# The chunk inverse of a two-way recurrent scan: the last doubling level applied instead of formed

### What does this kernel compute?

```python
def wkv_scan(s0, r, w, k, v, a, b, reverse):
    def step(s, inp):
        r_t, w_t, k_t, v_t, a_t, b_t = inp
        sa = jnp.einsum('bhvk,bhk->bhv', s, a_t)
        s = s * w_t[:, :, None, :] + sa[..., :, None] * b_t[:, :, None, :] + v_t[..., :, None] * k_t[:, :, None, :]
        return s, jnp.einsum('bhvk,bhk->bhv', s, r_t)
    xs = tuple(jnp.moveaxis(z, 1, 0) for z in (r, w, k, v, a, b))
    s, y = lax.scan(step, s0, xs, reverse=reverse)
    return jnp.moveaxis(y, 0, 1), s
```

### What was edited?

The last level (32 to 64 tokens) no longer forms the inverse: its product with the selected blocks is kept as a matrix, and the factored inverse is applied to r0 in two steps, first the y of the level before (`apply_inverse`), then the last factor (`apply_last`), with a copy by ScalarE between them. The turn and the join of the last level and their two copies go; r0 is computed where that join stood, into another bank. In the other levels only the columns that a level adds are computed, so `z` and `join` take two heads in one product (64x128 and 128x64 tiles), w is block-diagonal over the two heads, with zeros written once at the start, and ScalarE writes the new columns into y in place. The masks are reordered to the new columns and lose those of level 0. The copy of the chunk's end moves from VectorE to ScalarE.

```diff
@@ buffers
-            v.w = sb(nc, ctx, f"w{q}", [P, 2, HP, C])
+            v.w = sb(nc, ctx, f"w{q}", [P, 2, HP, 2, HC])
+            last = sb(nc, ctx, f"w_last{q}", [P, (2 * HP + 1) * C])
...
@@ gpsimd, at the start
+            for v in group:
+                pool.memset(v.w[:, :, :, :, :], 0.0)
+                for e in range(2):
+                    kept = slice((1 - e) * HC, (2 - e) * HC)
+                    ins = pool.tensor_copy(v.last[:, e, :, kept], eye[:, :, kept].to_broadcast([P, HP, HC]))
+            ins.then_inc(zeroed, 1)
+            pool.wait_ge(zeroed, 2)
             pool.wait_ge(halved, 1)
...
@@ scalar
             def inverse(s, l):
                 v = group[s % 2]
                 act.wait_ge(pe_done[s % 2], at("pe", s, f"d{l}"))
-                for i in range(2):
-                    ins = act.activation(v.y[:, i::2, :], heads(v.Q[i][:, 0:W]), ACT.Copy)
+                for d in range(2):
+                    ins = act.activation(new_columns(v.y[HALVES[d], :, :], l, d),
+                                         v.Q[1][HALVES[d], 0:W].rearrange("p (n b m) -> p n b m", n=NH, m=LEVELS[l]), ACT.Copy)
...
+            def take_v(s):
+                v = group[s % 2]
+                act.wait_ge(pe_done[s % 2], at("pe", s, "v"))
+                act.activation(v.t[:, :, :, :].rearrange("p j d c -> p d j c"), v.bothP.rearrange("p d (j c) -> p d j c", c=C),
+                               ACT.Copy).then_inc(act_done[s % 2], 1)
...
+            def chunk_end(s):
+                v = group[s % 2]
+                act.wait_ge(exp_done[s % 2], th(s))
+                for d in range(2):
+                    ins = act.activation(v.end[s // 2 % 2][HALVES[d], :], v.gx[HALVES[d], :, 0 if d else C - 1], ACT.Copy)
+                ins.then_inc(ends_ok[s % 2], 1)
...
             for h in TURNS:
+                if inside(h - 1):
+                    take_r0(h - 1)
                 if inside(h + 2):
                     decay_rate(h + 2)
                 if inside(h):
                     turned(h, 1)
                 if inside(h - 1):
-                    take_r0(h - 1)
+                    take_v(h - 1)
...
                     copy_a(h)
-                    turned(h, LAST)
                 if inside(h + 1):
                     end_columns(h + 1, 3)
-                if inside(h):
-                    inverse(h, LAST)
...
@@ vector
             def level(s, l):
                 v = group[s % 2]
-                lev = g.c(f"lev{LEVELS[l]}i").unsqueeze(1).to_broadcast([P, HP, C])
+                lev = g.c(f"lev{LEVELS[l]}").rearrange("p (e t) -> p e t", e=2).unsqueeze(2).to_broadcast([P, 2, HP, HC])
                 dve.wait_ge(pe_done[s % 2], at("pe", s, f"z{l}"))
-                for i in range(2):
-                    ins = dve.tensor_tensor(v.w[:, i], heads(v.P[i][:, 0:W]), lev, ALU.mult)
+                for par in range(2):
+                    dst = v.last_new[HALVES[par]] if l == LAST else v.w[HALVES[par], :, :, par]
+                    src = v.bothP[HALVES[par]].rearrange("p e (j i t) -> p e j i t", j=HP, i=2)[:, :, :, par]
+                    ins = dve.tensor_tensor(dst, src, lev[HALVES[par]], ALU.mult)
...
@@ tensor
-            def solve(s):
+            def apply_inverse(s):
                 v = group[s % 2]
                 pe.wait_ge(act_done[s % 2], at("act", s, "r0"))
-                for n in range(NH):
+                pe.wait_ge(dve_done[s % 2], at("dve", s, f"w{LAST}"))
+                for j in range(HP):
+                    for par in range(2):
+                        for d in range(2):
+                            mm = pe.matmul(v.P[d][HALVES[par], j * C:(j + 1) * C], v.y[HALVES[d], 2 * j + par], v.r0[HALVES[d], 2 * j + par],
+                                           start=True, stop=True)
+                mm.then_inc(pe_done[s % 2], 1)
+
+            def apply_last(s):
+                v = group[s % 2]
+                pe.wait_ge(act_done[s % 2], at("act", s, "v"))
+                for j in range(HP):
                     for d in range(2):
-                        mm = pe.matmul(v.B[1][HALVES[d], n * C:(n + 1) * C], v.y[HALVES[d], n], v.r0[HALVES[d], n], start=True, stop=True)
+                        for par in range(2):
+                            mm = pe.matmul(v.P[par][HALVES[d], j * C:(j + 1) * C], v.last[HALVES[par], 1 - d, j], v.t[HALVES[par], j, d],
+                                           start=True, stop=True)
                 mm.then_inc(pe_done[s % 2], 1)
...
@@ tensor, z
                 for j in range(HP):
-                    for par in range(2):
-                        for d in range(2):
-                            mm = pe.matmul(v.P[d][HALVES[par], j * C:(j + 1) * C], v.ai[HALVES[d], 2 * j + par], v.y[HALVES[d], 2 * j + par],
-                                           start=True, stop=True)
+                    for d in range(2):
+                        pair = slice(2 * j, 2 * j + 2)
+                        mm = pe.matmul(v.P[1 - d][:, j * C:(j + 1) * C], v.ai[HALVES[d], pair].rearrange("p n t -> p (n t)"),
+                                       new_columns(v.y[HALVES[d], pair, :], l, d), start=True, stop=True)
...
@@ tensor, join
                 for j in range(HP):
                     for d in range(2):
-                        for par in range(2):
-                            mm = pe.matmul(v.Q[par][HALVES[d], j * C:(j + 1) * C], v.t[HALVES[par], j, d], v.w[HALVES[par], d, j],
-                                           start=True, stop=True)
+                        mm = pe.matmul(v.Q[1][HALVES[d], j * C:(j + 1) * C], v.t[:, j, d], v.w[:, 1 - d, j].rearrange("p i t -> p (i t)"),
+                                       start=True, stop=True)
...
             for h in TURNS:
                 if inside(h):
                     z(h, 1)
                     turned(h, 1)
                 if inside(h - 1):
-                    r0(h - 1)
+                    apply_inverse(h - 1)
                 if inside(h):
                     join(h, 1)
                 if inside(h - 1):
-                    solve(h - 1)
+                    apply_last(h - 1)
...
                 if inside(h):
                     z(h, LAST)
-                    turned(h, LAST)
                 if inside(h + 3):
                     logits(h + 3)
                 if inside(h):
-                    join(h, LAST)
+                    r0(h)
```

More of the change, by code:

```diff
@@ L60, in _constants @@
     }
-    for m in LEVELS:
-        between = (q // (2 * m) == t // (2 * m)) & (q // m != t // m)
-        parts[f"lev{m}i"] = between | (q == t)
+    for m in LEVELS[1:]:
+        x = t % (C // 2)
+        to = x // m * 2 * m + t // (C // 2) * m + x % m
+        between = (q // (2 * m) == to // (2 * m)) & (q // m != to // m)
+        parts[f"lev{m}"] = between | (q == to)
     parts["eps"] = np.full((P, 1), EPS)
@@ L647, in phase_wkv @@
     W = HP * C
+    HC = C // 2
     names = {
-        "pe": ["g0", "g1", "g2", "g3"] + [f"{k}{l}" for l in LV for k in "ztd"] + ["r0", "u", "s"],
+        "pe": ["g0", "g1", "g2", "g3"] + [f"{k}{l}" for l in LV[:-1] for k in "ztd"] + [f"z{LAST}", "r0", "v", "u", "s"],
         "dve": ["g0", "g1", "g2", "g3"] + [f"w{l}" for l in LV] + ["s"],
-        "act": ["e0", "e1", "e2", "e3"] + [f"{k}{l}" for l in LV[:-1] for k in "ty"] + ["a", f"t{LAST}", f"y{LAST}", "r0", "u"],
+        "act": ["e0", "e1", "e2", "e3"] + [f"{k}{l}" for l in LV[:-1] for k in "ty"] + ["a", "r0", "v", "u"],
         "pool": ["key", "end", "b", "ai", "y0a", "y0"],
@@ L671, in inside, with new_columns @@
         return 0 <= s < NS
+    def new_columns(ap, l, d):
+        return ap.rearrange("p n (b i m) -> p n b i m", i=2, m=LEVELS[l])[:, :, :, 1 - d]
     HALVES = (slice(0, C), slice(C, P))
@@ L693, in phase_wkv @@
             v.t = sb(nc, ctx, f"t{q}", [P, HP, 2, C])
-            v.w = sb(nc, ctx, f"w{q}", [P, 2, HP, C])
+            v.w = sb(nc, ctx, f"w{q}", [P, 2, HP, 2, HC])
+            last = sb(nc, ctx, f"w_last{q}", [P, (2 * HP + 1) * C])
+            v.last = last[:, 0:2 * W].rearrange("p (e j t) -> p e j t", e=2, j=HP)
+            v.last_new = last[:, :].rearrange("p (e x) -> p e x", e=2)[:, :, 0:W].rearrange("p e (j t) -> p e j t", j=HP)[:, :, :, 0:HC]
             v.B = [g.ps[4 * q + i] for i in range(4)]
             v.P, v.Q = v.B[0:2], v.B[2:4]
+            v.bothP = g.wide_ps[:, 4 * q * 512:(4 * q + 2) * 512].rearrange("p (b n) -> p b n", b=2)[:, :, 0:W]
             group.append(v)
@@ L756, in _ @@
             step = Chain(pool, chain_p)
+            eye = g.c("eye").unsqueeze(1)
             for d in range(2):
@@ L760, in _ @@
             pool.wait_ge(zeroed, 1)
+            for v in group:
[5 more added lines that the diff above has]
+            pool.wait_ge(zeroed, 2)
             pool.wait_ge(halved, 1)
-            eye = g.c("eye").unsqueeze(1)
             def fade(s):
@@ L851, in take_r0 @@
                 act.wait_ge(pe_done[s % 2], at("pe", s, "r0"))
```

(33 more changed lines are left out.)

### What does the profiler show before the change?

One profiled execution on the slowest core, in us unless ns is written; L12 is line 12 of the kernel. 1 busy time (PEld: TensorE's weight loads), 2 busy tenths in 40 slices (PEclk: granted clock), 3 DMA queues, 4 the chain that ended last, 5 costly groups with the idle time before them and its releaser, 6 DMA issues. The chain is left out here.

```text
span 2312.9 us, 51142 instructions
## 1 busy us (share of the span) xinstructions
PE 2078.9 (90%) x21502; PEld 1653.5 (71%) x21502; DVE 1562.6 (68%) x2308; ACT 1243.9 (54%) x2319; POOL 654.8 (28%) x463
## 2 busy tenths in 40 slices
PE   4999998699999988991899999999859999999989
PEld 3788886577888843780788888888747778866667
DVE  4566664788888746326799999999766846556531
ACT  5422222476666664432688888888545434357530
POOL 0000020565666500115022322323034455400011
PEclk9999999799999999995899999999979999999999
DMA  8222260222333148426699999999645364240032
GB/s 289 57 69 74 66 163 20 62 61 61 72 72 72 45 165 303 145 110 237 241 356 395 386 394 393 385 388 387 245 152 162 110 216 119 85 132 2 3 113 79
DMA packets 163504, 398.04 MB, mean 172 GB/s; under 512 B 13630, under 2 KB 57036, under 8 KB 163276
## 3 DMA queue, kind: packets, MB, share of 16 engines
q1 hardware_dynamic: 148780, 346.51, 42.5%
q0 software_dynamic: 12096, 44.05, 6.9%
q10 hardware_dynamic: 2400, 4.21, 0.5%
HBM read 347.01 MB, written 46.14 MB: 170 GB/s over the span
## 5 line engine op out<-in xcount | busy, mean ns | idle before, releaser
L1958 DVE TENSOR_TENSOR exp_w_lo<-mixT,exp_w_hi 128x2048 fp32r<-128x2048 f32 x124 | 278.8, 2284 | 21.4 <-ACT exp_w_hi L1915 21.3
L1915 ACT ACTIVATE exp_w_hi<-mixT 128x1024 fp32r<-128x1024 f32 x256 | 255.0, 1053 | 53.3 <-PE banks L1877 36.0
L2171 POOL TENSOR_TENSOR w_lo<-mixT,w_hi 128x512 fp32r<-128x512 f32 (+1 forms) x108 | 145.7, 1370 | 167.0 <-ACT w_hi L2247 164.3
L1877 PE MATMUL banks<-exp_w_hi,xsT_lo 128*128 128x512 f32 x512 | 160.8, 396 | 5.7 <-DVE xsT_lo L1962 5.7
L1877 PE MATMUL banks<-exp_w_lo,xsT_hi 128*128 128x512 f32 x512 | 158.8, 392 | 0.0
L1877 PE MATMUL banks<-exp_w_hi,xsT_hi 128*128 128x512 f32 x512 | 158.5, 391 | 0.0
L1845 POOL DMA_INDIRECT moe_rows<-exp_out,idxT x16 | 25.2, 1574 | 436.7 <-DVE exp_out L2017 436.7
L2229 PE MATMUL banks<-w_hi,h_lo 128*128 128x512 f32 (+1 forms) x320 | 123.6, 386 | 7.8 <-POOL w_lo L2171 5.3
L2229 PE MATMUL banks<-w_hi,h_hi 128*128 128x512 f32 (+1 forms) x320 | 120.7, 377 | 0.0
L2229 PE MATMUL banks<-w_lo,h_hi 128*128 128x512 f32 (+1 forms) x320 | 120.5, 377 | 0.0
L1830 POOL DMA_INDIRECT xs<-xn_rows,idxT x16 | 116.0, 7251 | 14.5 <-DVE idxT L1989 5.9
(11 more groups left out here) (395 smaller groups left out, 5764.9 us busy)
## 6 DMA issues: line engine op xcount, KB each, us to landing
mixT<-in_exp_w_up_dram SPq DMA_DIRECT2D x62, 1024.0 KB, 10.2
mixT<-in_exp_w_gate_dram SPq DMA_DIRECT2D x34, 1024.0 KB, 9.0
mixT<-in_exp_w_down_dram SPq DMA_DIRECT2D x32, 1024.0 KB, 9.6
mixT<-in_w_in_dram SPq DMA_DIRECT2D x96, 256.0 KB, 2.8
ada_w_second<-in_ada_w_dram SPq DMA_DIRECT2D x16, 1024.0 KB, 9.6
kaT<-in_exp_w_down_dram SPq DMA_DIRECT2D x16, 1024.0 KB, 7.0
exp_w<-in_exp_w_down_dram SPq DMA_DIRECT2D x16, 1024.0 KB, 7.5
kaT<-in_exp_w_gate_dram SPq DMA_DIRECT2D x15, 1024.0 KB, 10.7
```

Source lines behind the costliest of these rows:

```text
L1877: mm = pe.matmul(g.ps[bank + q][:, :], lhs[:, kk, :], wide[:, k, q * 512:(q + 1) * 512], start=(kk == 0 and p == 0), stop=(kk == KT - 1 an ...
L1915: last = act.activation(wh[:, n % RH, k, :], w[n % RING][:, k, :], ACT.Copy)
L1958: dve.tensor_tensor(wl[:, n % RH, :, :], w[n % RING], wh[:, n % RH, :, :], ALU.subtract).then_inc(lo_ok, 1)
L2171: pool.tensor_tensor(wl[:, q % SR, 0:width(q)], w[:, q % WR, 0:width(q)], wh[:, q % SR, 0:width(q)], ALU.subtract).then_inc(w_lo, 1)
```

### How long did it take before?

| | |
|---|---|
| time, median of 3 (range) | 2315.76 us (2314.75 to 2321.91) |
| profiled execution: time, span | 2314.78, 2312.9 us |
| busy over the span: TensorE | 2078.9 us (90%), 21502 matmuls |
| VectorE | 1562.6 us (68%) |
| ScalarE | 1243.9 us (54%) |
| GpSimd | 654.8 us (28%) |
| 600 to 650 us, inside the scan: TensorE, VectorE, ScalarE, GpSimd | 48.45, 42.90, 33.34, 33.52 us of 50.00 |

### What was predicted before the run?

TensorE, busy nearly without a gap in twenty scan rounds and tied into a ring with ScalarE, was the limit. Savings of 0.75 us x 20 = 15 us against 3.5 us at the start gave -11.5 us: 2304 us, range 2290 to 2315.

### Did it help?

Change in run time: +0.81%.

The changed kernel is slower: 2333.9 us (median of 6, 2331.84 to 2341.67) against 2315.12 us (median of 6, 2312.62 to 2321.91) for the kernel before. The ratio is 1.0081, 95% interval 1.0066 to 1.0095: some 19 us, a small change but clear of the noise.

What follows compares the result with a forecast made beforehand.

Steps and rivals of the forecast that it cites:

- the term for the paired products: Level products and joins in each scan round: half the count, larger tiles, 0.05 us saved each, some 0.45 us a round.
- What the last level is worth: Each scan round: dropping last turn, join and solve (2.54 us) for two products (about 1.5 us) saves TensorE 1.04 us.
- The end of a round: Round's tail: next first product starts as GpSimd's first-inverse half ends, so shortening TensorE's work before it gives almost nothing.
- The longer start: Before TensorE begins: GpSimd clears and copies four more buffers, costing some 3.5 us.
- The way to a slower kernel: Scan rounds: larger tiles save nothing, two more ScalarE copies delay turn copies 0.4 us; 8 us later, 2324 us; chance 0.10.

### Why was the prediction wrong?

The forecast was 2304 us, faster; the change measured 2333.9 us against 2315.12, a ratio of 1.0081.

**The main cause is the level product that takes two heads at once.** With 64x128 stationary tiles a level's 16 weight loads took 0.97 us, 61 ns each; the 32 loads of 64x64 tiles that they replace took 0.56 us, 17.5 ns each. There are five such products in a round, 2 us more in all, and TensorE is busy for 98% of the scan's steady part (196.31 of 200 us), so little of it can hide. With only this loop put back to single heads, all else as changed, the kernel ran at 0.9943 (0.9924 to 0.9962) of the kernel before instead of 1.0081, and a round fell from 21.03 to 19.75 us. With the wide tiles kept and half the columns moved, a round stayed at 20.92 us, so it is the width of what is loaded, not the columns that are moved through it, that costs.

**The step that failed** is the term for the paired products: it took each as 0.05 us cheaper because there are half as many, about 0.45 us a round gained. The joins did nearly so (72.8/100 = 0.73 us to 55.7/80 = 0.70 us each); their 128x64 tiles still have 64 columns to load. The level products went the other way, from 0.75 to 1.15 us each (115.0/100): +0.40 us, +2 us a round. Joins and level products were put into one term, although one pairing made the tile longer and the other made it wider. Together the four groups in the forecast's sum (level products, joins, turns, solve) went from 237.3 to 253.6 us: 0.8 us of TensorE a round more, where 1.5 us less was forecast. Since TensorE's gaps shrank too (7.4 to 3.7 us of 200), a steady round grew by 0.44 us.

Why one pairing is free and the other dear shows in the starts of the single loads in the traces, between 560 and 800 us.
A row of this shape was in the trace before, though no clean price: the Gram products, 64x128 tiles with 192 columns moved, took 72.1/640 = 0.113 us each, against 0.023 us for a 64x64 product of the levels (75.1/3200), and 8 of their loads took 0.63 us. Their bursts came 162 ns apart (median), more than the 111 ns of the level products, which stayed at 112 ns when these moved 32 columns instead of 64.

**What the last level is worth** was right for TensorE and too large on the path. Leaving out the last turn, join and solve for two quadrant products was to save 1.04 us a round; the pieces measured as forecast (28.6/20 = 1.43 us for the two products, forecast 1.5), and with the last level alone applied, on the kernel before, TensorE was busy 218.78 instead of 230.66 us of 240, 1.0 us a round less. Yet that kernel gave a ratio of 0.9979 (0.9963 to 0.9995), 5 us in all, and in its trace the rounds took 20.58 us as before: the freed time came back as idle time of TensorE, "issue" above all, 13.3 us in 240 us against 5.4 us. What holds TensorE there isn't shown.

**The end of a round** was to give nothing, because GpSimd's half of the first inverse would hold the next round's first product. With the last level alone applied, on the kernel before, that was borne out in part: TensorE waited there for GpSimd 6 times, 1.8 us in 240 us (before once, 0.4 us). In the changed kernel the product no longer waits for GpSimd (done at 604.36 us) but for TensorE itself, until 604.61 us. **The longer start**, for GpSimd's clearing and copying, was put at 3.5 us; TensorE's first product moved from 395.61 to 398.11 us, of which 0.51 us was there at the start of the scan, so 2 us.

**The way to a slower kernel** that the forecast named had the larger tiles cost as much as those that they replace, with ScalarE's copies late by 0.4 us a round. Its 8 us come out as these 0.4 us over 20 rounds; the 3.5 us of the start, which it names too, are not in them. The larger tiles cost 0.40 us more for each level product, and the chance of a slower kernel, 0.10, was too small for a tile shape that no one had priced.

About 32 us hang on the one loop (1.0081 less 0.9943, of 2315 us). In the profiled executions the 19 rounds took 403.1 us with the wide tiles and 371.7 us with single heads: 22.9 of the 31.4 us lie in 18 rounds and 8.5 in one early round, 29.10 against 20.61 us. It lay in a stretch at the lower granted clock (0.50 of full speed from 425 to 450 us, which is 1.2 of 2.4 GHz; 0.78 in the kernel before, 0.80 with single heads), and against the kernel before, where the round took 20.01 us, it makes 9.1 of the 19.6 us by which the span grew. Whether the wide tiles or chance set the clock there isn't shown. With wide tiles and half the columns moved the same round took 23.03 us, but the first round began 2.1 us later and the part behind the scan took 4.6 us longer, so that the total was much the same; how much of the 32 us is the clock's stays open. So does which of the remaining parts (joins of two heads, copies in place, the chunk's end on ScalarE) makes the kernel with single-head level products faster than the one with the last level alone, 0.9943 against 0.9979.

### What carries over to other kernels?

And when an engine is busy nearly all the time, a saving of its work is worth what the next limit lets through: 1 us of TensorE a round became some 0.25 us (5 us over 20 rounds, 1 to 9 us by the interval).

### What did the hardware show that was not expected?

TensorE's idle time "issue" did not go with the number of its matmuls alone: from 560 to 800 us it was 13.3 us in the kernel with the last level alone (7199 matmuls in that window), 5.4 us in the kernel before (7323), 4.3 us with single-head level products (6732) and none that is listed in the changed kernel (5535). The queue that brings instructions moved 57, 58, 53 and 44 packets in it. Whether TensorE waited for its instructions wasn't tried.
